# Adding the causal mask to the row biases on VectorE, and a ring of three early key buffers

### Which function is being tuned?

```python
def fox_prompt(q, k, v, logf):
    ...
    def block(i):
        ...
        s = jnp.einsum('bqhd,bkhd->bhqk', q_blk, k, preferred_element_type=jnp.float32) * scale
        s = s + (F_blk[..., :, None] - Fh[..., None, :])
        qpos = i * QBLOCK + jnp.arange(QBLOCK)
        s = jnp.where(kpos[None, :] <= qpos[:, None], s, NEG_INF)
        p = jax.nn.softmax(s, axis=-1)
        return jnp.einsum('bhqk,bkhd->bqhd', p.astype(v.dtype), v)
...
def fox_sample(q, k_new, v_new, logf_new, cache_k, cache_v, cache_logf, page_table):
    ...
    k_past = cache_k[page_table].reshape(DB, P, N_HEADS, HEAD_DIM)
    ...
    s = jnp.einsum('bqhd,bkhd->bhqk', q, k_all, preferred_element_type=jnp.float32) * HEAD_DIM ** -0.5
```

### What does the change do?

From slot 8 on (x >= 8, RT is 8) the product of the identity and the mask is left out. Instead, VectorE holds a copy of the row biases (NFM) in which the diagonal block has the mask added: behind the minimum of each block it waits for that to end, copies the unmasked biases over the block just used, and adds the mask to the next block. For the first block of a head the mask is added ahead of the minimum. The copy takes the place of one of the four early key buffers, so the ring has three; the second early tile is loaded somewhat later, since its buffer held query weights.

```diff
-KE = 4
+KE = 3
...
+        NFM = ACC[:, 3, :]
...
-        KE_SLOTS = [ACC[:, 2, :], ACC[:, 3, :], WR[:, 2, :], WR[:, 1, :]]
+        KE_SLOTS = [ACC[:, 2, :], WR[:, 2, :], WR[:, 1, :]]
...
                     early_keys(0)
-                    early_keys(1)
                     sp.wait_ge(ob_free, O["q", 1] + 1)
                     sp.dma_start(q_d, QB[0:NB, :]).then_inc(q_st, 16)
                     sp.wait_ge(qw_used, 2)
+                    early_keys(1)
                     early_keys(2)
-                    early_keys(3)
...
-                    diag = c + n == w
+                    diag = c + n == w and x < RT
...
+            def masked_bias(hh, i):
+
+                cols = slice(i * P, (i + 1) * P)
+                link(dve.tensor_tensor(NFM[:, cols], NF[hh][:, cols], causalR[:].bitcast(F32), ALU.add))
+
...
-                    dve.tensor_tensor_reduce(L[x % 2][:, 0:w], S[:, 0:w], NF[hh][:, 0:w], -SCALE, 3e38,
+                    if i == 0 and x >= RT:
+                        masked_bias(hh, 0)
+                    dve.tensor_tensor_reduce(L[x % 2][:, 0:w], S[:, 0:w], (NF[hh] if x < RT else NFM)[:, 0:w], -SCALE, 3e38,
                                              ALU.add, ALU.min, negm[:, x % 2:x % 2 + 1]).then_inc(s_free, 1)
+                    if i + 1 < RT and x >= RT:
+                        dve.wait_ge(s_free, U["s", x] + 1)
+                        dve.tensor_copy(NFM[:, w - P:w], NF[hh][:, w - P:w])
+                        masked_bias(hh, i + 1)
```

More of the change, by code:

```diff
@@ L518, in query_weights @@
                     sp.wait_ge(ob_full, O["q", 0] + 1)
-                sp.dma_start(KE_SLOTS[2 + p % 2], t["w_in"][3 * p]).then_inc(qw_ld[p % 2], 16)
+                sp.dma_start(KE_SLOTS[1 + p % 2], t["w_in"][3 * p]).then_inc(qw_ld[p % 2], 16)
             def early_keys(n):
@@ L1326, in sample_queries @@
                         ins = pe.matmul(ob[0:NB, (p % 2) * P:(p % 2 + 1) * P], xs_raw[:, k * NB:(k + 1) * NB],
-                                        KE_SLOTS[2 + p % 2][:, k * P:(k + 1) * P], start=(k == 0), stop=(k == KC - 1))
+                                        KE_SLOTS[1 + p % 2][:, k * P:(k + 1) * P], start=(k == 0), stop=(k == KC - 1))
                     ins.then_inc(ob_full if p % 2 else qw_used, 1)
```

### What did one profiled run look like?

One profiled execution on the slowest core, in us unless ns is written; L12 is line 12 of the kernel. 1 busy time (PEld: TensorE's weight loads), 2 busy tenths in 40 slices (PEclk: granted clock), 3 DMA queues, 4 the chain that ended last, 5 costly groups with the idle time before them and its releaser, 6 DMA issues. The chain is left out here.

```text
span 1386.0 us, 21314 instructions
## 1 busy us (share of the span) xinstructions
PE 1342.4 (97%) x7605; PEld 1079.1 (78%) x7605; DVE 662.1 (48%) x1020; ACT 359.0 (26%) x527; POOL 591.0 (43%) x280
## 2 busy tenths in 40 slices
PE   7899999999989889999999999999999999999997
PEld 5889999999879887677777777777777776666675
DVE  4744555533566582554536355554634334321327
ACT  3524444442331332112111202121210201111116
POOL 1016676744100036666576747477562212121114
PEclk9999999999999999999999999999999999999999
DMA  7334453511125217777777877778686545467533
GB/s 243 108 108 161 133 183 114 161 55 41 52 99 202 96 60 219 262 244 243 225 253 246 265 242 236 238 236 266 205 267 204 168 146 190 155 267 276 222 145 122
DMA packets 111770, 255.02 MB, mean 184 GB/s; under 512 B 12849, under 2 KB 22962, under 8 KB 106281
## 3 DMA queue, kind: packets, MB, share of 16 engines
q1 hardware_dynamic: 102384, 247.00, 53.6%
q10 hardware_dynamic: 8320, 4.19, 1.1%
q0 software_dynamic: 960, 2.47, 0.5%
HBM read 243.73 MB, written 10.12 MB: 183 GB/s over the span
## 5 line engine op out<-in xcount | busy, mean ns | idle before, releaser
L851 POOL TENSOR_TENSOR WL<-WR,WH 128x1024 fp32r<-128x1024 f32 x55 | 131.9, 2400 | 425.3 <-ACT WH L1073 425.3
L769 POOL TENSOR_TENSOR AR<-AR,QB 128x1024 f32<-128x1024 f32 x96 | 231.7, 2431 | 101.4 <-DMA AR<-cache_k 91.1
L1476 PE MATMUL PSM<-XH,WH 128*128 128x512 f32 x672 | 215.7, 402 | 0.0
L1476 PE MATMUL PSM<-XL,WH 128*128 128x512 f32 x672 | 210.7, 395 | 0.0
L1476 PE MATMUL PSM<-XH,WL 128*128 128x512 f32 x672 | 210.7, 394 | 0.0
L2043 DVE TENSOR_TENSOR ACC<-ACC,PSM 128x512 f32<-128x512 f32 x160 | 108.8, 684 | 142.4 <-PE PSM L1486 142.0
L1476 PEld LDWEIGHTS PSM<-XH,WH 128*128 128x128 f32 x672 | 121.9, 188 | 53.3 <-issue 27.6
L1073 ACT CAST WH<-WR 128x1024 fp32r<-128x1024 f32 x55 | 57.5, 1047 | 367.3 <-PE PSM L1476 190.8
L1476 PEld LDWEIGHTS PSM<-XH,WL 128*128 128x128 f32 x672 | 126.3, 188 | 30.0
L1476 PEld LDWEIGHTS PSM<-XL,WH 128*128 128x128 f32 x672 | 126.2, 188 | 29.6
L1486 PE MATMUL PSM<-R 128*128 128x512 f32 x528 | 148.5, 390 | 0.1
(11 more groups left out here) (268 smaller groups left out, 2153.5 us busy)
## 6 DMA issues: line engine op xcount, KB each, us to landing
AR<-cache_v SPq DMA_DIRECT2D x256, 256.0 KB, 3.4
AR<-cache_k SPq DMA_DIRECT2D x192, 256.0 KB, 3.5
AR<-ws SPq DMA_DIRECT2D x37, 1024.0 KB, 6.4
WR<-ffn SPq DMA_DIRECT2D x66, 512.0 KB, 4.9
WR<-w_in SPq DMA_DIRECT2D x20, 512.0 KB, 4.7
ACC<-cache_k SPq DMA_DIRECT2D x32, 256.0 KB, 3.1
WR<-cache_k SPq DMA_DIRECT2D x32, 256.0 KB, 3.1
WR<-w_o SPq DMA_DIRECT2D x5, 1024.0 KB, 4.9
```

Source lines behind the costliest of these rows:

```text
L769: pool.tensor_tensor(keys, keys, QB[:].rearrange("p (o n) -> p o n", o=1).to_broadcast([P, KP, AW]), ALU.mult).then_inc(k_mul, 1)
L851: pool.tensor_tensor(lo, WR[:, raw_weight(e), :], hi.bitcast(F32), ALU.subtract).then_inc(ffn_lo, 1)
L1476: ins = pe.matmul(out[:, hc], (hi, lo)[a][:, k * P:(k + 1) * P], x[b][:, k, hc], start=(k == 0 and n == 0), stop=(k == KC - 1 and n == 2))
```

### How fast was the old version?

| what | value |
| --- | --- |
| median of three runs | 1391.11 us (1390.49 to 1394.08) |
| the profiled execution | 1387.89 us, span 1386.0 us |
| TensorE (PE) busy | 1342.4 us, 97% of the span |
| VectorE (DVE) busy | 662.1 us, 48% |
| ScalarE (ACT) busy | 359.0 us, 26% |
| GpSimd (POOL) busy | 591.0 us, 43% |
| mask products L1290 | 64, first at 58.4 us, last at 373.2 us |

### Faster or slower?

New time over old: 1.015, so slower.

The changed kernel takes 1411.28 us (median of four runs, 1405.35 to 1412.75) against 1390.8 us for the kernel before beside it. The ratio is 1.015 with a 95% interval of 1.0129 to 1.0171: 18 to 24 us slower, where a gain of 4 to 5 us had been forecast.

The account below looks back on a forecast made before the run. TensorE was taken to bound the attention. From 1391.1 us, 4.8 us for mask products came off and 0.5 us of costs was added, giving 1386.8; the forecast was 1386.6 us, 8 times in 10 between 1383.0 and 1390.8.

Parts of the forecast that it names:

- TensorE sets the pace in the attention: From 220 to 260 us TensorE is busy 39.71 of 40 us, so work taken from its queue saves time nearly one for one.
- each mask product: 56 of 64 removed from TensorE's queue, 0.06 to 0.11 us each by distance of starts; taken as 0.085 us, 4.8 us.
- the stages behind: Stages after the attention were to start as much earlier and keep the gain.
- VectorE's added work: 56 additions and 49 copies of 128x128, at most 0.6 us a slot, some 30 us, hidden in idle time; cost 0 to 1 us.
- The 0.29 us: Time of VectorE's row operation of 128x128 size, from which the added copies and additions were estimated.
- The ring of three: Early key buffers: 2.3 to 3.7 us a tile against one needed in about 3.6 us; TensorE hardly waits, 0 to 1 us.
- The strongest way to slower: Late key loads delay VectorE's reductions and transposed-block copies: 0.3 us for 29 tiles, 9 us, about 1395 us; slower by over 0.3%: 0.09.

### Why was the prediction wrong?

The forecast was 1386.6 us (its own sum, 1391.1 - 4.8 + 0.5, gives 1386.8), with a range of 1383.0 to 1390.8 us; the kernel took 1411.28 us.

- **TensorE sets the pace in the attention, and each mask product is worth 0.06 to 0.11 us, 4.8 us in all.** Right for the attention. With the products left out and nothing in their place the attention's last seven heads took 262.73 us instead of 268.11 us, 5.4 us or 0.096 us a product. That the stages behind keep all of it is not borne out: the whole kernel took 1385.49 us against 1389.41 us (2.2 to 5.1 us less).
- **VectorE's added work is at most 0.6 us a slot, some 30 us in all, and stays hidden at a cost of 0 to 1 us.** This is the step that failed, and the main cause of the loss. Undisturbed, copy and addition do take 0.23 and 0.28 us. But both work from SBUF to SBUF, and when GpSimd was running they waited for it: 28 copies lasted 1.41 us on the mean and 12 additions 2.29 us, up to 2.5 us, 57 us on top of their own 27 us. In 9 slots copy and addition together took 3.0 to 4.9 us. VectorE's copies of transposed blocks stood behind them, TensorE waited for these (14.2 of its 22.3 us of waits) and idled 19 us more than before. Its clock fell to the lower level behind four of the waits, which made its own work some 11 us longer than in the kernel with no mask and nothing in its place (270.17 us for 259.14 us). Less the 5.4 us saved on mask products, that is about the 24.5 us by which these seven heads grew. Against the kernel with no mask, VectorE's added work thus cost 29.9 us, where 0 to 1 us had been put down. The same instructions put beside the kernel before, with all else as it was, cost the whole amount: 1414.9 us against 1389.55 us. The same number and size of them with an input in PSUM were never held (0.29 and 0.30 us each), and the kernel took 1390.56 us. With GpSimd's early key products cut from 2.4 to 0.33 us the changed kernel took 1390.96 us.
- The 0.29 us had been taken from the row minimum of 128 columns, an instruction that reads PSUM. It was the right size and the wrong kind. The trace of the kernel before did show the right kind, outside the stretch that had been read: behind the attention a copy of 8x32 elements from SBUF to SBUF took 0.16 us at the shortest and 2.42 us at the longest, and an operation of 8x8 elements 0.15 and 2.36 us. A small instruction whose longest is some fifteen times its shortest is the sign to look for. The timeline of the kernel before shows one of them, which ended with the two products of GpSimd that had begun ahead of it (841.33 and 841.30 us):

```profile
836.54 4.76 POOL L769 TENSOR_TENSOR AR<-AR,QB 128x1024 f32<-128x1024 f32 x2
...
838.91 2.42 DVE L1995 COPY PDN<-PN 8x32 f32<-8x32 f32 x1
```

  The Trainium skill's "SBUF — State Buffer" names such pairs in "Who interferes with whom"; the prediction did not ask which operands lie where. An estimate of the time held, from rows of the kernel before: GpSimd was busy 158 of 268 us in the stretch, mostly in instructions of 2.4 us, so 0.59 of the instructions meet one and wait 1.2 us on the mean, 105 times 0.59 times 1.2 us or 74 us. 57 us were measured. For the copies the estimate fits (35 us for 33 us); of the additions only 12 of 56 were held.
- **The ring of three costs 0 to 1 us.** Right. With only the ring changed the kernel took 1387.68 us, ratio 0.9993 (0.9981 to 1.0006), though GpSimd waited 19.6 us for key loads instead of 0.8 us.
- **The strongest way to slower, about 1395 us** (late key loads hold VectorE at its reductions, its copies of transposed blocks come late, TensorE waits), had the right end of the chain and the wrong start: the smaller ring, which was shown to cost nothing.
- Getting rid of the hold by way of PSUM did not bring the gain either. There VectorE's 0.6 us stood ahead of the row minimum, TensorE's waits grew from 3.4 to 8.4 us, and the 5 us were used up. What the same work behind the minimum would cost without a hold is not shown.

### What carries over to other kernels?

Before work is moved to VectorE, look for the operands' places and at GpSimd in the same stretch: a copy from SBUF to SBUF or an operation on two SBUF operands can last as long as GpSimd's instruction, whatever its own size. An operand in PSUM or a place where GpSimd is idle avoids the hold; the work's own time, put ahead of what another engine waits for, can still use up the gain, as it did here. On an in-order engine ask for the longest hold and for what stands behind it. And where TensorE sets the pace, price its waits together with the clock: here 19 us of idling brought 11 us of slower work, and 6.5 us of idling brought none.

### What did the runs show of the hardware that was not expected?

- A 0.23 us copy of VectorE lasted up to 2.43 us and a 0.28 us addition up to 2.50 us under GpSimd instructions of 2.4 us. The products on GpSimd didn't suffer on the mean: 2427 ns after, 2431 ns before, over all 96.
- VectorE's reduction of one SBUF operand (1.216 us with and without GpSimd), and its operations with an input in PSUM, 68 of them under a running GpSimd instruction at 0.29 to 0.30 us, were not held.
- The hold went over from one GpSimd instruction to the next: the copy was let go at 173.97 us, and the addition begun at 173.89 us was held by the product that had started at 173.83 us. Where the addition was first, it was not held: one that began at 229.02 us, 0.07 us ahead of an instruction of GpSimd, took 0.28 us, and GpSimd's took 2.45 us, where that kind lasted at most 2.41 us in the attention of the kernel before.
- Shortening the 32 early products on GpSimd took away 31 of 57 us of holds and 22.8 of the 29.9 us that the seven heads took over the kernel with no mask.
- The clock fell behind TensorE's waits of 1.97, 2.67, 3.15 and 3.14 us, and not behind one of 3.28 us.
